# Encoder step on eight cores: later state products, earlier weighted keys, a split normalisation and low halves per 128 rows

### What does this kernel compute?

```python
z = h @ w_in                                  # h = rms_norm(x); split into q, k, v, gate of both groups, and the indexer's
# retention, 4 heads of 128: state and output
kv = einsum('bnjhd,jh,bnjhe->nbhde', k, w_end, v)          # keys weighted by decay
s_final, s_starts = scan(lambda s, kv_n: (g_block * s + kv_n, s), s0, kv)
o = o_intra + o_cross
y_r = silu(g) * ((o - mean(o)) * rsqrt(var(o) + EPS)) * gn_gain
# attention, 8 heads of 64: the indexer's scores choose 256 keys of each query (136 for the sample)
scores = where(admissible, sum_h w[t, h] * relu(q_idx[t, h] . k_idx[s]), NEG)
idx = top_k(scores, topk)
y_a = softmax(q . k[idx]) . v[idx]
x = x + concat(y_r, y_a) @ w_out
x = x + square(relu(rms_norm(x) @ w_up)) @ w_down
y = rms_norm(x)
```

### Which lines change?

It has four parts. State products of the retention tiles are placed three products after their tile, not two. The weighting of the keys of tile 3 of head 0 stands ahead of the query rotation and the selection in the list. The normalisation of the retention output is split in two items, `("rn", 0)` up to the reciprocal and the square root and `("rn", 1)` behind three more products, and the finishing of heads 2 and 3 comes one product earlier. GpSimd subtracts its low halves with one instruction for each block of 128 rows, and no longer with one for all its blocks (eight, or four where VectorE takes the other half).

```diff
-KT_LAG = 3
+KT_LAG, ST_LAG = 3, 3
...
+    def early(item):
+
+        entry = next(e for e in pending if e[1] == item)
+        pending.remove(entry)
+        tl.append(item)
+
...
             later(1, ("kw" if kind == "R" else "ahl", n, t))
-            later(2 if kind == "R" else KT_LAG, ("st" if kind == "R" else "kt", n, t))
+            later(ST_LAG if kind == "R" else KT_LAG, ("st" if kind == "R" else "kt", n, t))
...
     tile("R", 0, 3)
-    tl += dots[24:] + [("qr", 2), ("select", 0)]
+    tl += dots[24:]
+    early(("kw", 0, 3))
+    tl += [("qr", 2), ("select", 0)]
     product(("sm", "Q", 3))
...
-    finish(2, 2)
-    finish(3, 5)
-    later(7.5, ("rn",))
+    finish(2, 1)
+    finish(3, 4)
+    later(6.5, ("rn", 0))
+    later(9.5, ("rn", 1))
     chunk("A", 3)
     attention(3)
...
-                elif kind == "rn":
+                elif kind == "rn" and item[1] == 0:
                     act.wait_ge(n_rec, 1)
                     act.activation(rs[:, 2, 0, :], rs[:, 1, 0, :], ACT.Sqrt)
...
                     pool.wait_ge(w_hi, hi_count(c))
-                    hi, lo = (split(c)[:, a, k, 0:w] for a in range(2))
-                    pool.tensor_tensor(lo, raw(c)[:, k, 0:w], hi.bitcast(F32), ALU.subtract).then_inc(w_lo_pool, 1)
+                    for i in range(k.start, k.stop):
+                        hi, lo = (split(c)[:, a, i, 0:w] for a in range(2))
+                        ins = pool.tensor_tensor(lo, raw(c)[:, i, 0:w], hi.bitcast(F32), ALU.subtract)
+                    ins.then_inc(w_lo_pool, 1)
...
-                elif kind == "rn":
+                elif kind == "rn" and item[1] == 0:
                     for k in range(2):
                         ins = dve.tensor_scalar(rs[0:M[k], 0, k, :], mv[0:M[k], k, :, 1], EPS, None, ALU.add)
                     chain(ins)
                     for k in range(2):
                         ins = dve.reciprocal(rs[0:M[k], 1, k, :], rs[0:M[k], 0, k, :])
                     ins.then_inc(n_rec, 1)
+                elif kind == "rn":
                     dve.wait_ge(n_rstd, 1)
                     for k in range(2):
                         m = M[k]
```

### Where does the old version spend its time?

One profiled execution on the slowest core, in us unless ns is written; L12 is line 12 of the kernel. 1 busy time (PEld: TensorE's weight loads), 2 busy tenths in 40 slices (PEclk: granted clock), 3 DMA queues, 4 the chain that ended last, 5 costly groups with the idle time before them and its releaser, 6 DMA issues.

```text
span 575.5 us, 10444 instructions; the slowest of 8 cores (568.1 to 575.6 us)
## 1 busy us (share of the span) xinstructions
PE 500.4 (87%) x3927; PEld 452.0 (79%) x3927; DVE 286.1 (50%) x652; ACT 222.3 (39%) x547; POOL 223.5 (39%) x391
## 2 busy tenths in 40 slices
PE   2646988689889795999989999999798999999994
PEld 2344966489879694879868969999687999999994
DVE  1285578999999998544454343223435311100002
ACT  2637566444442522553657554324433211100002
POOL 0453153797996564747735544333300000000000
PEclk9967988789979998999999999999788899999997
DMA  8968311202120210221142120081297999996000
GB/s 240 293 184 265 115 31 46 75 1 83 29 85 2 92 56 0 74 79 42 28 143 78 34 95 0 1 234 52 76 313 252 296 303 337 339 306 205 2 1 38
DMA packets 20834, 70.88 MB, mean 123 GB/s; under 512 B 4232, under 2 KB 11272, under 8 KB 14128
## 3 DMA queue, kind: packets, MB, share of 16 engines
q1 hardware_dynamic: 20784, 70.21, 38.6%
HBM read 68.44 MB, written 1.76 MB: 122 GB/s over the span
## 4 chain that ended last, share of the span: by engine, by line
PE 58%; DVE 27%; issue 5%; ACT 5%; DMA 4%; POOL 1%; SPq 1%; ACTq 0%; DVEq 0%
PE psum L1182 20%; PE psum L1191 19%; DVE mask_bias L1514 6%; DVE mask_bias L1555 6%; PE psum L1210 3%; DMA idx_score<-in_xT_other 3%; PE psum L1356 2%; PE psum L1262 2%; DVE select_state L1558 2%; PE psum L1386 2%; PE psum L1447 2%; DVE select_state L1533 2%; PE psum L1336 1%; DVE x_split L1623 1%; PE psum L1238 1%
## 5 line engine op out<-in xcount | busy, mean ns | idle before, releaser
L1191 PE MATMUL psum<-w_split,x_split 128*128 128x256 f32 x1344 | 175.7, 289 | 0.4 <-ACT att_qT L909 0.4
L1191 PEld LDWEIGHTS psum<-w_split,x_split 128*128 128x128 f32 x1344 | 167.8, 195 | 2.6 <-ACT att_qT L909 1.4
L909 ACT ACTIVATE z_tiles<-psum,rms 128x256 f32<-128x256 f32 (+1 forms) x64 | 30.1, 471 | 93.8 <-PE psum L1191 87.3
L736 POOL TENSOR_TENSOR rope_tmp<-z_tiles,sin 128x64 f32<-128x64 f32 (+1 forms) x64 | 22.6, 353 | 94.5 <-ACT z_tiles L909 93.4
L1143 POOL TENSOR_TENSOR w_split<-w_raw,w_split 128x1024 fp32r<-128x1024 f32 (+1 forms) x13 | 47.1, 3622 | 31.2 <-ACT w_split L909 30.8
L1182 PE MATMUL psum<-h,w_late 128*128 128x132 f32 x512 | 59.1, 279 | 0.0
L1182 PEld LDWEIGHTS psum<-h,w_late 128*128 128x128 f32 x512 | 59.0, 193 | 0.0
L1182 PE MATMUL psum<-u,w_late 128*128 128x132 f32 x512 | 57.8, 276 | 0.0
L1182 PEld LDWEIGHTS psum<-u,w_late 128*128 128x128 f32 x512 | 57.7, 190 | 0.0
L1191 PE MATMUL psum<-w_split,own_split 128*128 128x256 f32 x336 | 48.3, 306 | 8.5 <-DVE w_split L1629 5.2
L1191 PEld LDWEIGHTS psum<-w_split,own_split 128*128 128x128 f32 x336 | 45.7, 211 | 9.9 <-issue 9.9
(11 more groups left out here) (225 smaller groups left out, 784.7 us busy)
## 6 DMA issues: line engine op xcount, KB each, us to landing
w_late<-in_w_chunks SPq DMA_DIRECT2D x36, 1024.0 KB, 9.6
w_raw<-in_w_chunks SPq DMA_DIRECT2D x15, 1024.0 KB, 5.8
x_in_more<-in_xT_other SPq DMA_DIRECT2D x5, 512.0 KB, 11.1
heads_out<-in_x_other SPq DMA_DIRECT2D x4, 512.0 KB, 7.2
x_rows<-in_x_other SPq DMA_DIRECT2D x3, 512.0 KB, 7.5
w_raw_more<-in_w_chunks SPq DMA_DIRECT2D x1, 1024.0 KB, 16.1
idx_score<-in_xT_other SPq DMA_DIRECT2D x2, 512.0 KB, 12.0
z_tiles<-in_cache_k_att SPq DMA_DIRECT2D x16, 64.0 KB, 2.0
```

What stands on the lines that cost most here:

```text
L736: eng.tensor_tensor(b[:, :, 0, :], v[:, :, 1, :], tab(s[0], r, heads, half), ALU.mult)
L909: return act.activation(out, in_, ACT.Copy, scale=scale)
L1191: ins = pe.matmul(ps[0:r, bank, 0:w], tile_split(t, a, k), halves[:, b, k, 0:w], start=q == 0, stop=q == len(passes) - 1)
```

### What were the times without the change?

| what | value |
|---|---|
| time, median of 3 runs | 578.53 us (578.21 to 579.33) |
| profiled execution | 577.36 us, span of the slowest core 575.6 us |
| spans of the eight cores | 568.1 to 575.6 us |
| TensorE (PE) busy | 500.4 us, 87% |
| VectorE (DVE) busy | 286.1 us, 50% |
| ScalarE (ACT) busy | 222.3 us, 39% |
| GpSimd (POOL) busy | 223.5 us, 39% |
| chain that ended last | PE 58%, DVE 27%, issue 5%, ACT 5%, DMA 4% |

### Did it help?

The edit saved 0.76% of the run time.

The changed kernel took 574.27 us (median of 4 runs, 573.83 to 574.54) against 578.52 us before: ratio 0.9924, 95% interval 0.9909 to 0.9939, so 4.3 us or 0.8% faster.

What follows compares the result with a forecast made beforehand. VectorE's selection bounded the kernel before the second score product; freed, TensorE becomes the limit. Terms 6.8 + 1.5 + 2 + 0.5 + 1.5 - 1.3 = 11 us gave 567.5 us, between 561 and 574.

Steps and rivals of the forecast that it cites:

- The long GpSimd instruction holds VectorE off.: In the selection, GpSimd's low-half subtraction delays VectorE's two-column operations to 4.30, 4.45 and 4.43 us; usually 0.2 to 0.4 us.
- the three holds: Three VectorE operations on two columns in the selection, 4.30, 4.45 and 4.43 us; shortening them gives back about 11 us.
- TensorE gets all of the 6.8 us, and the pieces cost it 1.3 us.: Before the second score product: the 6.8 us wait goes; seven more GpSimd instructions per chunk lengthen one wait by 1.3 us.
- State products one tile later give the 1.5 us stop and about 2 us of clock.: On TensorE: later state products remove a 1.5 us wait; slow-clock tiles after such stops give back perhaps 2 us.
- The earlier weighted keys give 0.5 us.: At TensorE's 4.8 us stop ending at 110.96 us: 0.5 us, as query transposes need GpSimd's query split, ending at 111.5.
- The split normalisation gives 0, as TensorE has no gaps there.: Normalisation in two parts acts where TensorE has no gaps, so it gains 0.
- Shorter GpSimd instructions give VectorE 1.5 us after 230 us.: After 230 us, shorter GpSimd instructions spare VectorE's attention work some holds: 1.5 us gained.
- The slower side: pieces of over 1 us in five or six chunks, 591 us.: Pieces over 1 us beside VectorE: about 4 us per whole chunk, 24 us added, near 591 us; slower 0.04.

### Why was the prediction wrong?

**Main cause.** The prediction gave 567.5 us, 11 us faster; measured were 574.3 us, 4.3 us faster. The change moved the limit ahead of the attention from VectorE to GpSimd. VectorE's selection became 11.1 us shorter (102.0 us up to its scan, before 113.1), since GpSimd's long low-half instructions no longer held its small operations for 4.3 to 4.5 us. But the same work in pieces cost GpSimd more (237.2 us busy against 223.5), and TensorE, which needs GpSimd's low halves and rotated keys, came later: counted from the selection's start, it reached the second score product after 120.8 us, where before it had arrived after 115.6 us and stood waiting until 120.7 (medians of eight cores). With the pieces alone it arrived after 124.3 us. So in the median the product starts no sooner. The 4.3 us are those of the slowest core, as the late cores are gone: the product started after 122.1 us at the latest and the rest took up to 350.6 us, after the change 121.0 and 347.8 us. Of the 2.8 us between the slowest cores' traces 1.6 lie ahead of the selection, and whether the change has a part in those stays open. With half of GpSimd's low work left out in five chunks the changed kernel took 565.4 us, 9 us less for 9 us less of GpSimd's busy time, with VectorE held a little less too.

**"The long GpSimd instruction holds VectorE off."** Right: 4.29 us became 0.76 us. The Trainium skill, "SBUF — State Buffer", section "Who interferes with whom", describes the port pair that VectorE and GpSimd share as an exclusive lock; the traces agree, and show it in both directions: a GpSimd rotation beside VectorE's scan took 2.33 us instead of 0.46. That the three holds would give back about 11 us was right as well.

**"TensorE gets all of the 6.8 us, and the pieces cost it 1.3 us."** This step failed, twice. First, it took TensorE's arrival as fixed but for 1.3 us of new fixed cost in one wait. The fixed cost of a chunk was about right (eight pieces took 1.0 us more than one instruction), but not what hangs on it: GpSimd was busy 27.1 of 31 us from 132 to 163 us and 26.7 of 37 us from 163 to 200 us and already ended several of TensorE's waits. The term was mis-sized: with the pieces alone TensorE arrived 8.7 us later, and in the whole change 5.2 us later. Second, the 6.8 us belonged to core 0. Cores 5 and 7 of the same trace waited 0.44 us. The metric is the slowest of eight cores, and what the change did was to narrow their spread (566.6 to 577.7 us before, 568.0 to 572.8 us after) around a median that stayed (570.5 and 570.4 us). A core without the wait loses by the change: its product started after 118.4 us, and 120.8 us is the median now.

**"State products one tile later give the 1.5 us stop and about 2 us of clock."** The size of 3.5 us was right, but only on top of the pieces, and by another stop. With the pieces alone the kernel took 580.2 us, 0.4% slower than before, and VectorE waited 12 us for TensorE. Adding the later state products gave cores of 570.4 us in place of 574.0, 3.6 us less: TensorE does one more tile before it stops for the weighted keys that GpSimd's lateness delays. Without the pieces, the other three parts together gave nothing (ratio 1.001, 0.999 to 1.0031): TensorE arrived 3.3 us earlier, and only waited longer for the selection. So in the sum these 3.5 us could not stand beside the whole 6.8 us; they paid back a part of what the pieces had cost.

**"The earlier weighted keys give 0.5 us."** Not shown. TensorE's stop there ended at 111.0 us and ends at 110.3, now for the query transposes, but the selection on that core also began 1.6 us earlier. Without this part and the split normalisation the stop was the same 5.5 us and the cores' spans were the same.

**"The split normalisation gives 0, as TensorE has no gaps there."** The effect was right and the reason was not: before, TensorE stopped 2.95 us at 410 us, behind VectorE's normalisation. That stop went, and one of 4.94 us for the normalised rows came instead. From the second score product to the end the changed kernel took 346.3 to 347.8 us; with the pieces and the later state products alone it was 346.0 to 346.4.

**"Shorter GpSimd instructions give VectorE 1.5 us after 230 us."** Shown for about 0.5 to 0.8 us. From the second score product to the end, the two cores that had not waited before took 346.8 and 346.9 us, and the medians were 346.4 us with the pieces alone and 346.1 us with the later state products added. The six that had waited took 347.7 to 350.6 us; part of their surplus is the low clock right behind the wait (the score product took 2.08 us, not 1.19).

**"The slower side: pieces of over 1 us in five or six chunks, 591 us."** Pieces of over 1 us did occur, where GpSimd ran beside VectorE's long float32 operations: four took 5.54 us. That was one chunk, not five or six.

### What carries over to other kernels?

When one engine's work is cut up or moved to free another, compare its added busy time with its idle time in that stretch, and follow who waits for its results; the wait that goes is only an upper bound. Before taking a wait of the slowest core as the gain, look for it on the other cores: a wait that two of eight cores lack is partly chance, and a change can gain by removing the chance alone. Two parts that each give nothing may give something together when one moves the limit and the other makes room for it.

### What did the runs show of the hardware?

A subtraction of 128x2048 in one GpSimd instruction took 4.6 us, in eight of 128x256 5.6 us, so about 0.14 us for each added instruction, if nothing holds it. Beside VectorE's float32 operations on 128x1024, four of 128x256 took 5.54 us, or 1.4 us each. Cutting into two pieces did not always bound VectorE's hold by one piece: an operation on two columns was held for 5.37 us by pieces of 2.4 us, while at another pair VectorE got in between. And a stop of TensorE costs more than itself: after the 6.80 us wait the score product took 2.08 us at a granted clock of 0.50 (1.2 GHz), after 0.44 us it took 1.19 us at 1.00 (2.4 GHz), and the granted clock from 220 to 260 us was 0.91 and 1.00.
